# Order of weight casts, of one convolution input and of late loads in a two-block transformer kernel

**Profile.** How to read it: one execution, slowest core, us unless ns; L and a number is a source line. 1 busy time by engine, 2 the same in 40 slices (tenths; PEclk the granted TensorE clock), 3 DMA queues, 4 the chain that set the end, 5 groups by cost and what they waited for, 6 DMA issues and landing times.

```text
span 2235.1 us, 25793 instructions
## 1 busy us (share of the span) xinstructions
PE 2182.9 (98%) x10056; PEld 1802.9 (81%) x10056; DVE 1181.9 (53%) x1811; ACT 897.1 (40%) x1316; POOL 920.8 (41%) x438
## 2 busy tenths in 40 slices
PE   7979999999999999999999999989999999999999
PEld 6867888888888888888888888877777888888887
DVE  6883476444345243465762624994655323765351
ACT  6444444333333323344442424433575534443231
POOL 2522444444443343434444444635232453444443
PEclk9989999999999999999999999999999999999999
DMA  3201232323322222222232224222111232232232
GB/s 130 66 20 43 92 103 96 101 88 99 113 91 84 90 85 80 94 79 88 92 103 95 97 90 159 95 76 76 57 38 67 85 132 96 95 104 95 94 104 94
DMA packets 57513, 200.29 MB, mean 90 GB/s; under 512 B 6385, under 2 KB 7025, under 8 KB 57137
## 3 DMA queue, kind: packets, MB, share of 16 engines
q1 hardware_dynamic: 57392, 198.65, 26.6%
HBM read 194.17 MB, written 4.19 MB: 89 GB/s over the span
## 4 chain that ended last, share of the span: by engine, by line
PE 91%; DVE 4%; ACT 3%; issue 2%; DMA 0%; SPq 0%; POOL 0%; DVEq 0%; ACTq 0%; POOLq 0%
PE ps L308 27%; PE ps L310 27%; PE ps L309 27%; PE ps L336 2%; PE ps L337 2%; PE ps L338 2%; PE ps L351 1%; DVE SC L1343 1%; DVE SM L1341 1%; PE ps L1128 1%; PE ps L389 0%; DMA WS<-in_w 0%; PE ps L1659 0%; ACT L1864 0%; ACT SC L1851 0%
## 5 line engine op out<-in xcount | busy, mean ns | idle before, releaser
L289 POOL TENSOR_TENSOR WL<-WS,WH 128x1024 fp32r<-128x1024 f32 (+2 forms) x362 | 855.8, 2365 | 1201.9 <-ACT WH L279 1201.9
L308 PE MATMUL ps<-H,WH 128*128 128x512 f32 (+1 forms) x1776 | 701.6, 395 | 17.9 <-DVE H L473 8.9
L309 PE MATMUL ps<-H,WH 128*128 128x512 f32 (+1 forms) x1776 | 694.6, 391 | 0.0
L310 PE MATMUL ps<-H,WL 128*128 128x512 f32 (+1 forms) x1776 | 694.5, 391 | 0.0
L279 ACT ACTIVATE WH<-WS 128x1024 fp32r<-128x1024 f32 (+2 forms) x362 | 374.6, 1037 | 432.1 <-PE ps L310 337.7
L308 PEld LDWEIGHTS ps<-H,WH 128*128 128x128 f32 (+1 forms) x1776 | 335.1, 189 | 92.6 <-issue 10.4
L310 PEld LDWEIGHTS ps<-H,WL 128*128 128x128 f32 (+1 forms) x1776 | 334.7, 188 | 71.5 <-issue 0.8
L309 PEld LDWEIGHTS ps<-H,WH 128*128 128x128 f32 (+1 forms) x1776 | 335.2, 189 | 67.4 <-issue 0.8
L308 PE MATMUL ps<-G,WH 128*128 128x512 f32 x880 | 344.7, 392 | 1.5 <-DVE G L1437 1.5
L310 PE MATMUL ps<-G,WL 128*128 128x512 f32 x880 | 343.4, 390 | 0.0
L309 PE MATMUL ps<-G,WH 128*128 128x512 f32 x880 | 343.4, 390 | 0.0
(11 more groups left out here) (212 smaller groups left out, 2028.0 us busy)
## 6 DMA issues: line engine op xcount, KB each, us to landing
WS<-in_w SPq DMA_DIRECT2D x337, 512.0 KB, 3.2
WS<-in_w SPq DMA_DIRECT2D x24, 384.0 KB, 3.0
X<-in_x SPq DMA_DIRECT2D x8, 256.0 KB, 5.3
xs<-X SPq DMA_DIRECT2D x1, 2048.0 KB, 9.1
X<-xs SPq DMA_DIRECT2D x8, 256.0 KB, 5.1
out<-X SPq DMA_DIRECT2D x8, 256.0 KB, 2.9
X<-in_sg SPq DMA_DIRECT2D x1, 1344.0 KB, 5.6
SC<-in_rot SPq DMA_DIRECT2D x4, 256.0 KB, 3.7
```

The source lines that it names most:

```text
L289: e.tensor_tensor(lo, raw, hi.bitcast(F), ALU.subtract).then_inc(*P.sig("w_lo", i))
L308: e.matmul(out, lh, rh, start=start, stop=False)
L309: e.matmul(out, lh, rl, start=False, stop=False)
L310: return e.matmul(out, ll, rh, start=False, stop=stop)
```

**Starting point.**

| | before |
|---|---|
| median of three runs | 2239.4 us (2236.9 to 2240.54) |
| profiled execution: own time / span | 2236.9 us / 2235.1 us |
| TensorE busy (matmul) | 2182.9 us, 98% of the span |
| VectorE / ScalarE / GpSimd busy | 1181.9 / 897.1 / 920.8 us |
| granted TensorE clock, mean of the span | 0.99 |
| chain that ended last | TensorE 91%, VectorE 4%, ScalarE 3% |
| TensorE busy, 210 to 800 / 1080 to 1372 us | 589.32 of 590 / 292.00 of 292 us |
| TensorE busy, 1460 to 1470 us | 4.40 of 10 us, clock 0.69 |
| load of a 512 KB unit, issue to landing | 3.2 us, median |

**Task.**

```python
def conv_ffn(h, w_up, conv_w, conv_b, w_down):          # three of them
    u = h @ w_up                                         # 1024 -> 2 * 2816
    up = jnp.pad(u, ((0, 0), (CONV_W - 1, 0), (0, 0)))
    u = sum(up[:, j:j + seq] * conv_w[j] for j in range(CONV_W)) + conv_b
    a, b = u[..., :D_FF], u[..., D_FF:]
    return (jax.nn.silu(a) * b) @ w_down

# gated block
a = gelu(z_a); u, v = split(a)                           # "su", "sv", 512 wide each
y_a = (u * chunked_spatial_gating(layer_norm(v))) @ w_a_out
p, g_lin = split(z_b)                                    # "cp", "cgl", 512 wide each
c = causal_depthwise_conv(p * sigmoid(g_lin), cv_w, cv_b)      # 31 taps
y_b = silu(layer_norm(c)) @ w_b_out
y_c = stick_breaking_attention(rms(q), rms(k), vv) @ w_c_out   # "cqk", "cv"
merged = gate0 * y_a + gate1 * y_b + gate2 * y_c         # "gate", "y"
x = x + merged @ w_out                                   # "wo2"
```

**Change tried.**

- FFNs: after the middle tap of an up-projection unit ScalarE casts one unit less far ahead for the hidden tiles 1, 2 and 3.
- Gated block, TensorE: the product cp 2 moves from ahead of the spatial gating products ("gtg") to behind them, and its PSUM bank is no longer held.
- Gated block, ScalarE and GpSimd: the casts at su 1 move behind the second of the four copies of the normalised v; the sigmoid of the third convolution input moves ahead of the cast at cp 3.
- Gated block, VectorE: portions of five taps, not four, between the four su scalings; the last step of the convolution's layer norm moves two slots on.
- SyncE: the weights of the last gate branch are no longer loaded in one row up to two units past y 3, ahead of the eight reloads of x; they are loaded up to two units past y 0, 1, 2 and 3, each ahead of two reloads of x, and each reload waits for the low part of a merged block.

```diff
--- before.py
+++ after.py
@@ -554,7 +554,7 @@
                 e.wait_ge(*P.at("f_u", key))
                 e.activation(P.sc(slot * T), P.ps(key), ACT.Identity, bias=fp[:, 4 * m + 3:4 * m + 4],
                              scale=fp[:, 4 * m + 2:4 * m + 3]).then_inc(*P.sig("tap2", key))
-                hi_to(P, e, P.ahead(key, True) + (1 if p in (1, 2, 3) else 0))
+                hi_to(P, e, P.ahead(key, True))
             e.wait_ge(*P.at("conv", ("up", L, p)))
             e.activation(P.sc(s * T), P.sc(s * T), ACT.Silu).then_inc(*P.sig("silu", (L, p)))
             e.wait_ge(*P.at("mul", (L, p)))
@@ -1579,8 +1579,7 @@
 
 def pe_gated(P, e):
     def conv_input(k):
-        if k != 2:
-            feature(P, e, ("cp", k), P.hs(), ready=(lambda j: [("h_lo", ("ln1", j))]) if k == 0 else None)
+        feature(P, e, ("cp", k), P.hs(), ready=(lambda j: [("h_lo", ("ln1", j))]) if k == 0 else None)
         if k == 0:
             pe_sum(P, e, "ln1")
         if k == 1:
@@ -1593,7 +1592,6 @@
         pass
     for m in range(4):
         feature(P, e, ("su", m), P.hs())
-    feature(P, e, ("cp", 2), P.hs(), hold=True)
     for m in range(4):
         col = slice(128 * m, 128 * m + 128)
         if m == 0:
@@ -1608,7 +1606,6 @@
                         P.G(12288 + 256 * m, 256), P.G(13312 + 256 * m, 256), True, True)
             t.then_inc(*P.sig("gtg", (m, z)))
     conv_input(2)
-    drop(P, ("cp", 2))
     conv_input(3)
     bank(P, e, ("cst", "sum"), True)
 
@@ -1760,11 +1757,11 @@
     for j in range(4):
         e.wait_ge(*P.at("sv_var", j))
         e.activation(c_stats(P, j)[3], c_stats(P, j)[2], ACT.Sqrt).then_inc(*P.sig("sv_root", j))
-        if j == 0:
-            cast(("su", 1))
     for j in range(4):
         e.wait_ge(*P.at("sv_norm", j))
         e.activation(c_qq(P, j, 0), c_gt(P, j), ACT.Copy).then_inc(*P.sig("sv_hi", j))
+        if j == 1:
+            cast(("su", 1))
     for m in range(4):
         e.wait_ge(*P.at("su_in", m))
         e.wait_ge(*P.at("sv_lo", m))
@@ -1774,8 +1771,8 @@
     for m in range(4):
         e.wait_ge(*P.at("sg_mul", m))
         e.activation(c_ya(P, m, 0), P.TMP(P.slot_of("TMP", ("sg", m))), ACT.Copy).then_inc(*P.sig("ya_hi", m))
+    sigmoid(2)
     cast(("cp", 3))
-    sigmoid(2)
     cast(("cgl", 3))
     sigmoid(3)
     for m in range(8):
@@ -1973,7 +1970,7 @@
         e.wait_ge(*P.at("feat", ("su", m)))
         e.tensor_tensor(P.ps(("su", m)), P.ps(("su", m)), c_scale(P), ALU.mult).then_inc(*P.sig("su_in", m))
         if m < 3:
-            tick(4)
+            tick(5)
     for m in range(4):
         i, prev = P.take("TMP", 2, ("sg", m))
         e.wait_ge(*P.freed("TMP", prev))
@@ -2029,7 +2026,7 @@
             e.scalar_tensor_tensor(c, c, P.par("cvg", k), P.ps(("cn", "spread", 0)), ALU.mult, ALU.mult).then_inc(
                 *P.sig("c_normed", k))
         P.end["ps", ("cn", "spread", 0)] = ("c_normed", 3)
-    early = {3: centre, 5: sums, 9: lambda: dve_rstd(P, e, "cn", 1, 512, 0), 12: normed}
+    early = {3: centre, 5: sums, 9: lambda: dve_rstd(P, e, "cn", 1, 512, 0), 14: normed}
 
     def attend(n):
         if it := c_stage(n, 2):
@@ -2267,10 +2265,9 @@
         e.wait_ge(*P.at("sq" if m else "acc0", ("ln1", m) if m else "ln1"))
     e.wait_ge(*P.at("x_saved"))
     e.dma_start(c_sg(P, 0, 2688), P.d["sg"]).then_inc(*P.sig("sg", None, 16))
-    weights(("y", 2, 3), 1 + LEAD)
     for m in range(8):
-        if m == 6:
-            weights(("wo2", 3))
+        if m % 2 == 0:
+            weights(("y", 2, m // 2), 1 + LEAD)
         e.wait_ge(*P.at("mg_lo", m))
         e.dma_start(P.X(m), xs[:, m * T:(m + 1) * T]).then_inc(*P.sig(f"x_in{m}", 8 + m, 16))
     weights(("wo2", 7))
```

**Estimate beforehand.** TensorE was taken as the bound, busy 98% of the span, so only its idle time counted. FFN openings 7, gated stage 7 and last gate branch 3 summed to 17 us on 2239.4: 2256 us, range 2243 to 2265.

**Effect.** The edit cost 1.2% of the run time.

| | before | after |
|---|---|---|
| median | 2238.15 us (2235.84 to 2240.54, 4 runs) | 2268.15 us (2261.29 to 2269.86, 4 runs) |
| span of the profiled execution | 2235.1 us | 2268.2 us |
| TensorE busy | 2182.9 us | 2192.2 us |
| TensorE clock, mean of the span | 0.990 | 0.986 |

The change makes the kernel slower: the ratio after to before is 1.0125, 95% interval 1.0101 to 1.0148; the medians lie 30 us apart. The instructions are the same 25793; VectorE, ScalarE and GpSimd are busy for the same time within 1 us. The loss is waiting of TensorE (its idle time goes from 52 to 76 us), and some matmuls at the lower clock (its busy time grows by 9.3 us).

A forecast was written before the change was run, and what follows sets the result against it.

The forecast's parts named there:

- the last gate branch: Loads of y 1 to 3 follow the merged blocks' low half, landing about 1 us late each; 3 us with the output product.
- the gated stage: At the first q/k unit: cgl 3's high half waits for cp 2, delaying ya copies, sigmoid and q/k cast; 7 us lost.
- FFN openings: Openings of the three FFNs: seventh and eighth weight units cast late, stalls of 1.0 and 1.4 us; 7 us for three.
- The freed bank: Gated stage: the reorder frees the bank held for cp 2, at which TensorE stands 5.6 us at the first q/k unit.
- way to the other side: If FFN casts keep ahead and VectorE avoids TMP waits, most of 5.6 us returns: about 2234 us; 0.05 chance of faster.

**Why the prediction was right in direction and short in size.**

The forecast was slower, 2256 us with a range to 2265; measured were 2268.15 us against 2238.15, 30 us lost where 17 had been summed. The cause is four separate delays that TensorE waits for, and they add up within the intervals. With one put right at a time, the ratio to the kernel before fell from 1.0125 to 1.0078 (one weight cast of the gated stage moved back), 1.0085 (the loads of the last gate branch asked for earlier) and 1.0088 (the FFN casts put back); with these three right it was 1.0017, and with the layer norm step also put back 0.999. In microseconds: about 10.5, 9, 8 and 6. By the intervals of the ratios each of the first three is uncertain by an estimated 6 to 8 us; the traces, stretch by stretch, are sharper. The three singly sum to 0.0124 of the ratio, together they gave 0.0108, so no single one is the cause, and none was hidden behind another. What else the change holds costs nothing on balance that these runs show.

What failed are sizes and one missing term: the last gate branch was put at 3 us and lost 10.0, the gated stage at 7 and lost 10.6, and the later layer norm step was not in the sum at all.

- **FFN openings, forecast 7 us, 8.5 in the trace.** The step was that, without the one further cast, TensorE stalls twice in each FFN, 1.0 and 1.4 us. Right: the stalls were 1.0 and 1.1 us on the two units named, and each opening lost 2.6 to 3.2 us, the slower starts behind each stall counted in. With the casts put back alone the kernel took 2256.36 us, 8.3 us less by the ratio, and the first FFN stretch 766.63 us, against 769.31 with the change and 766.59 before.
- **Gated stage, forecast 7 us, 10.6 in the trace.** The chain was right link by link: moving cp 2 behind the gating products makes the cast of cgl 3 wait for it, the ya copies wait behind that cast, VectorE waits for TMP, the sigmoid comes late, and the first q/k unit is cast behind the sigmoid. The lateness was mis-sized. The sum had VectorE about 5 us late at the sigmoid, with cp 2 ending near 1449 us; the sigmoid came 14.0 us later than before on the clock of the span, 8 us once the 5.95 us lost ahead of it are taken off. cp 2 ended at 1457.8, or 1451.8 with the same 5.95 us off, nearly 3 us later than summed, and all behind it followed. The gating products ended only 0.7 us later than before; but behind a stall of 3.44 us their last ones and the first of cp 2 ran at half clock (0.50 granted from 1448 to 1452 us), for which the sum had no term. The stall has a likely cause of its own in the diff: with five taps, not four, between the su scalings the last su gelu starts 12.8 us behind the first, before 10.4. No run put that line back alone. With only the cast of cgl 3 moved behind the ya copies, VectorE's wait of 10.33 us and TensorE's of 8.79 us vanished, and the stretch took 197.52 us, against 208.79 with the change and 198.21 before. With only the order of sigmoid and cast put back, 3.9 us of the 10.6 returned. So the move of cp 2 harms by the place of one cast, not by itself.
- **Last gate branch, forecast 3 us.** The step was that loads issued behind the low half of a merged block come about 1 us late at each y unit. Right in kind, short in size: four stalls in the profiled run of the change, 7.4 us together, and 10.0 us of the stretch, some of it at a lower clock behind the third stall (0.86 from 1850 to 1860 us). That profile is the dearest of its kind: in three other kernels with the same loads the stalls summed to 4.1 to 5.1 us at the full clock, and the stretch lost 5.2 to 6.2. The time at which TensorE wants the first unit, 1789.5 us, stands in none of the rows that the forecast names for it (the trace has 1789.29), and the 1 us is the late end of its own range. The likely reason is the landing: a 512 KB load took 4.4 us from issue to landing from 1790 to 1880 us, 3.2 us before; the sum used "3.2 us or more". With the loads one unit further ahead, reloads unchanged, the kernel took 2255.03 us, 9 us less by the ratio; all four stalls vanished, and the stretch took 168.94 us, before 168.95. The Trainium skill, "Perfetto Trace Analysis", section "Identifying Performance Opportunities", says that a gap that repeats can mean too few buffers for the next tile. Here the gap repeated four times, and went with the same buffers and an earlier issue, so this trace shows another reason for the same picture.
- **The layer norm step two slots later, not in the sum at all.** This is the step of the prediction that was missing. TensorE stood 4.65 us at an attention product until that step had ended, in place of a stall of 2.78 us before; the attention stretch lost 3.9 us. With the other three put right, putting this step back took the time from 2243.13 to 2235.51 us, 6 us by the ratios.
- **The freed bank.** The forecast's way to the other side was that the bank held for cp 2 gives back its 5.6 us stall. The stall did vanish, but the wait for the weights took its place. With all four delays put right, cp 2 still behind the gating products, the kernel measured 2235.51 us against 2237.32: a gain of 2 us, by an interval from 4 us to none. Most of the 5.6 us is then spent earlier: TensorE waits 3.6 us for su gelus at the gating products and 1.1 us for a low half ahead of them, where the kernel before has no such wait.
- **The clock.** The sum had no term for it, and it started from TensorE's idle time alone. Of the 33.1 us between the two profiles 9.3 are busy time, for the same matmuls. After the 8.79 us stall the granted clock was 0.71 over the next 8 us; after the 4.65 us stall it was 0.57 over the next 4. A stall thus cost more than its length.

**What to carry to other kernels.**

When a matmul moves back in TensorE's list, look for whatever waits for its end: here a cast three units on, because of a ring of three buffers, and then for what stands behind that cast in the list of its own engine (the copies stood behind a wait of 9.80 us). Moving the one cast behind the copies gave about 10 us back. A step of an engine that is busy half the time can still hold up TensorE (VectorE, busy 52%, held an attention product for 4.65 us), so every reordered line of a diff gets a term in the sum, also the one that looks like a detail; and a load tied to an event needs its landing time counted from that event, with the traffic of the same stretch.

**What the runs showed that was not expected.**

The same attention waits, 1.56 us and shorter, came with the full clock behind them in some profiles and not in others: with only the cast of cgl 3 moved, the granted clock was 0.50 from 1590 to 1595 us, while the kernel before had 1.00 at the same place of its program. In that profile, and in those of the kernels with the sigmoid put back and with three repairs, the stretch between the first two attention waits took 24.0 us; it took 20.8 in the kernel before, in the changed one and in those with the loads or the FFN casts put right, and 22.4 with all four repairs. Why the clock fell in the one and not in the other was not settled.
